# A diagonal recurrence in a decoder step: turning back on GpSimd, turned inputs in PSUM, gate products between the outputs

**Profiler page.** How to read it: one execution, slowest core, us unless ns; L and a number is a source line. 1 busy time by engine, 2 the same in 40 slices (tenths; PEclk the granted TensorE clock), 3 DMA queues, 4 the chain that set the end, 5 groups by cost and what they waited for, 6 DMA issues and landing times.

```text
span 819.6 us, 12794 instructions
## 1 busy us (share of the span) xinstructions
PE 782.9 (96%) x5245; PEld 705.5 (86%) x5245; DVE 498.1 (61%) x776; ACT 426.9 (52%) x587; POOL 245.9 (30%) x97
## 2 busy tenths in 40 slices
PE   7897899999999999999998989999999999999995
PEld 5696789999999999999986878788888898888974
DVE  5999634231122111129665754578899898898885
ACT  5562325344444443463833333356867678587573
POOL 5000024775875977469830000102020100000000
PEclk9999899999999999999999999999999999999999
DMA  9519036425535452464369203698999899899701
GB/s 371 156 52 66 9 103 256 163 103 200 194 122 206 160 201 104 179 241 146 128 231 349 85 28 122 187 331 313 369 371 382 296 386 354 296 327 369 247 1 54
DMA packets 41467, 169.17 MB, mean 206 GB/s; under 512 B 13005, under 2 KB 14312, under 8 KB 33856
## 3 DMA queue, kind: packets, MB, share of 16 engines
q1 hardware_dynamic: 33488, 160.72, 53.6%
q10 hardware_dynamic: 6000, 1.57, 2.9%
q0 software_dynamic: 1920, 6.05, 2.6%
HBM read 159.92 MB, written 8.40 MB: 205 GB/s over the span
## 4 chain that ended last, share of the span: by engine, by line
PE 57%; DVE 17%; POOL 12%; issue 11%; ACT 3%; POOLq 0%; DVEq 0%; ACTq 0%
POOL w_lo L613 12%; PE pair L1741 6%; PE pair L1742 6%; PE pair L1743 6%; PE pair L2224 6%; PE pair L2219 5%; PE pair L2220 5%; PE pair L1775 4%; DVE m_lo L1092 3%; PE pair L2265 3%; PE pair L2266 3%; PE pair L2269 3%; PE pair L2285 2%; ACT m_hi L926 1%; PE pair L2092 1%
## 5 line engine op out<-in xcount | busy, mean ns | idle before, releaser
L613 POOL TENSOR_TENSOR w_lo<-ring,w_hi 128x2048 fp32r<-128x2048 f32 (+1 forms) x72 | 218.6, 3058 | 102.6 <-ACT w_hi L787 102.6
L1092 DVE TENSOR_TENSOR m_lo<-ring,m_hi 128x1792 fp32r<-128x1792 f32 (+1 forms) x120 | 195.0, 1647 | 31.9 <-ACT m_hi L926 30.6
L926 ACT CAST m_hi<-ring 128x1792 fp32r<-128x1792 f32 (+1 forms) x120 | 165.7, 1398 | 66.6 <-PE pair L2224 55.2
L1741 PE MATMUL pair<-x_hi,w_hi 128*128 128x280 f32 x544 | 160.1, 294 | 0.6 <-POOL w_lo L613 0.5
L1742 PE MATMUL pair<-x_lo,w_hi 128*128 128x280 f32 x544 | 158.5, 291 | 0.0
L1743 PE MATMUL pair<-x_hi,w_lo 128*128 128x280 f32 x544 | 158.5, 291 | 0.0
L787 ACT CAST w_hi<-ring 128x2048 fp32r<-128x2048 f32 x45 | 85.7, 1905 | 62.5 <-PE pair L1743 62.5
L1741 PEld LDWEIGHTS pair<-x_hi,w_hi 128*128 128x128 f32 x544 | 102.5, 188 | 4.0 <-DVE work L1362 2.2
L1742 PEld LDWEIGHTS pair<-x_lo,w_hi 128*128 128x128 f32 x544 | 102.3, 188 | 0.1
L1743 PEld LDWEIGHTS pair<-x_hi,w_lo 128*128 128x128 f32 x544 | 102.2, 188 | 0.0
L2219 PE MATMUL pair<-m_hi,xg_hi 128*128 128x448 f32 x256 | 94.9, 371 | 0.9 <-ACT xg_lo L961 0.9
(11 more groups left out here) (374 smaller groups left out, 1265.5 us busy)
## 6 DMA issues: line engine op xcount, KB each, us to landing
ring<-in_main SPq DMA_DIRECT2D x58, 1024.0 KB, 4.8
ring<-in_up SPq DMA_DIRECT2D x64, 896.0 KB, 6.4
ring<-in_down SPq DMA_DIRECT2D x56, 512.0 KB, 5.8
work<-in_sgla SPq DMA_DIRECT2D x8, 512.0 KB, 4.0
out_glas<-work SPq DMA_DIRECT2D x8, 512.0 KB, 2.9
xT<-in_xT SPq DMA_DIRECT2D x1, 1120.0 KB, 5.3
token_rows<-xtok_hi POOLq DMA_DIRECT2D x1, 1056.0 KB, 8.6
token_rows<-xtok_lo POOLq DMA_DIRECT2D x1, 1056.0 KB, 12.3
```

The source lines that it names most:

```text
L613: last = nc.gpsimd.tensor_tensor(w_lo[i % 3][:, t, :], ring[:, i % RAW, :].rearrange("p (t m) -> p t m", m=P)[:, t, :], w_hi[i % 3][:, t, ...
L926: nc.scalar.copy(m_hi[n % NHI][:, 0:size], ringf[:, at_:at_ + size]).then_inc(hi_ready, 1)
L1092: v.tensor_tensor(m_lo[:, at_:at_ + size], ringf[:, at_:at_ + size], m_hi[n % NHI][:, 0:size].bitcast(F32), ALU.subtract).then_inc(lo_read ...
L1741: mm(out, wh, hi, start=start, stop=False)
```

**Starting point.**

- time, median of 3 runs: 824.32 us (820.89 to 826.3)
- span of the profiled execution: 819.6 us
- TensorE busy: 782.9 us (96%)
- VectorE busy: 498.1 us (61%)
- ScalarE busy: 426.9 us (52%)
- GpSimd busy: 245.9 us (30%)
- share of the chain that ended last: PE 57%, DVE 17%, POOL 12%, issue 11%, ACT 3%

**Task.**

```python
def s5_mix(u, h0_re, h0_im, a_re, a_im, log_dt, b_re, b_im, c_re, c_im, d_skip):
    ...
    lb_re, lb_im, bb_re, bb_im = s5_discretize(a_re, a_im, log_dt, b_re, b_im)
    bu_re = jnp.einsum('gnp,btgp->btgn', bb_re, ug)
    bu_im = jnp.einsum('gnp,btgp->btgn', bb_im, ug)
    ...
    ac_re, ac_im, hr, hi = lax.associative_scan(s5_combine, (el_re, el_im, bu_re, bu_im), axis=1)
    ...
    y = (jnp.einsum('gpn,btgn->btgp', c_re.astype(jnp.float32), hr)
         - jnp.einsum('gpn,btgn->btgp', c_im.astype(jnp.float32), hi))
    y = y.reshape(Bn, T, D_SSM) + d_skip.astype(jnp.float32) * uf
...
    y_a = pool_mix(u_full, start_pos, n_past, w_pool, pool_scale)
    y_b, hr, hi = s5_mix(u_b, h0_re, h0_im, a_re, a_im, log_dt, b_re, b_im, c_re, c_im, d_skip)
    z = jax.nn.gelu(y_b)
    y_b = z * jax.nn.sigmoid(z @ w_glu + b_glu)
    h = h + jnp.concatenate([y_a, y_b], axis=-1) @ w_out
    h = h + swiglu(rmsnorm(h, norm_ffn), w1, w3, w2)
```

**Patch.** Turning back of blocks 0 to 2 is moved to GpSimd; block 3 stays on VectorE. `turn_in` writes its result over the chunk inputs in PSUM (`rot`), and `scan` reads it there; the scans write two alternating tiles, the second of them in the place of `sig`. TensorE's chunk inputs of a later block therefore wait for a scan (`scanned`) and no longer for the products of `turn_in`. On TensorE the first part of block 0's outputs goes ahead of the last chunk inputs, the first gate product of each column goes ahead of the outputs of blocks 2 and 3, and the pooling products keep their place before the last gate products. A one-column Sigmoid stands behind the Gelus on ScalarE. Lines that only rename a semaphore are left out.

```diff
@@ -158,8 +158,9 @@
         uS = region(ST, UW)
         toep = region(ST, P)
         hP = region(2, ST * (VW + 1)).rearrange("p x (j m) -> p x j m", j=ST)
-        turned = region(2, STEP * NSTEP).rearrange("p x (j m) -> p x j m", j=4)
+        turned = [region(2, 4 * NSTEP).rearrange("p x (j m) -> p x j m", j=4)]
         sig = region(2, T)
+        turned.append(sig.rearrange("p a b -> p (a b)")[:, 0:8 * NSTEP].rearrange("p (x j m) -> p x j m", x=2, j=4))
         cblk = region(2, ST, 32)
         bcmp = region(2, ST, 16)
         ccmp = region(2, ST, 16)
@@ -172,8 +173,9 @@
         cP = ringx[:, 4096:8192].rearrange("p (j x d c) -> p j x d c", j=ST, x=2, d=4)
         bP = ringx[:, 8192:12288].rearrange("p (j x d c) -> p j x d c", j=ST, x=2, d=4)
         scr0 = sq[:, :, :].rearrange("p a b -> p (a b)")
-        rotA, rotB, backC, backS = (
+        poolC, poolS, rotB, backC = (
             scr0[:, 8 * NSTEP * n:8 * NSTEP * (n + 1)].rearrange("p (x j m) -> p x j m", x=2, j=4) for n in range(4))
+        backS = rotB
         ycat = region(DC, T)
         upad = region(NG, 16 + NPROMPT)
         z = region(4, T)
...
@@ -601,9 +604,21 @@
             nc.gpsimd.memset(toep, 0.0)
             nc.gpsimd.memset(upad[:, :, 0:16], 0.0)
             nc.gpsimd.memset(hP[:, :, :, NSAMP:NSAMP + 1], 0.0).then_inc(zeroed, 1)
-            pool.wait_ge(hs_ready, 1)
+
+            for b in range(3):
+                full = [P, 2, 4, NSTEP]
+                c, s = (bc(turnT[:, x, 4 * b:4 * b + 4].unsqueeze(1), full) for x in range(2))
+                h = hP[:, :, 4 * b:4 * b + 4, NSAMP + 1:]
+                pool.wait_ge(scanned, b + 1)
+                if b:
+                    pool.wait_ge(h_pool, b)
+                nc.gpsimd.tensor_tensor(poolC, turned[b % 2], c, ALU.mult)
+                nc.gpsimd.tensor_tensor(poolS, turned[b % 2], s, ALU.mult).then_inc(pool_link, 1)
+                pool.wait_ge(pool_link, b + 1)
+                nc.gpsimd.tensor_tensor(h[:, 0], poolC[:, 0], poolS[:, 1], ALU.subtract)
+                nc.gpsimd.tensor_tensor(h[:, 1], poolC[:, 1], poolS[:, 0], ALU.add).then_inc(h_pool, 1)
+            pool.wait_ge(hs_ready, 2)
             pool.dma_start(s5p_out, glast).then_inc(states_out, 16)
-            pool.wait_ge(hs_ready, 1)
             pool.dma_start(s5s_out, hS).then_inc(states_out, 16)
 
             def low_part(r, i, pieces=1):
...
@@ -766,6 +781,7 @@
             act.dma_start(pools_d, pbuf[:, :, :, 1:]).then_inc(pool_states, 16)
             for b in range(4):
                 outputs_gelu(b)
+            nc.scalar.activation(par[:, 19, 0:1], par[:, 0, 0:1], ACT.Sigmoid)
             for g in range(4):
                 act.wait_ge(dense_done, DENSE_POOL + g + 1)
                 nc.scalar.activation(ycat[:, g, :], banks[g % 2][:, 0:T], ACT.Copy,
...
@@ -1282,38 +1298,42 @@
                 full = [P, 2, 4, NSTEP]
                 vs = pairs[b % 2][:, :, 0:4 * VW].rearrange("p x (j m) -> p x j m", j=4)
                 c, s = (bc(turnT[:, x, 4 * b:4 * b + 4].unsqueeze(1), full) for x in range(2))
+                rot = pairs[b % 2][:, :, 0:4 * NSTEP]
                 dve.wait_ge(v_done, b + 1)
                 v.tensor_copy(buS[:, :, 4 * b:4 * b + 4, :], vs[:, :, :, NSTEP:VW])
-                v.tensor_tensor(rotA, vs[:, :, :, 0:NSTEP], c, ALU.mult)
-                v.tensor_tensor(rotB, vs[:, :, :, 0:NSTEP], s, ALU.mult).then_inc(v_used, 1)
-                dve.wait_ge(v_used, b + 1)
-                v.tensor_tensor(rotA[:, 0], rotA[:, 0], rotB[:, 1], ALU.add)
-                link(v.tensor_tensor(rotA[:, 1], rotA[:, 1], rotB[:, 0], ALU.subtract))
+                link(v.tensor_tensor(rotB, vs[:, :, :, 0:NSTEP], s, ALU.mult))
+                link(v.tensor_tensor(rot.rearrange("p x (j m) -> p x j m", j=4), vs[:, :, :, 0:NSTEP], c, ALU.mult))
+                v.tensor_tensor(rot[:, 0], rot[:, 0], rotB[:, 1].rearrange("p j m -> p (j m)"), ALU.add)
+                link(v.tensor_tensor(rot[:, 1], rot[:, 1], rotB[:, 0].rearrange("p j m -> p (j m)"), ALU.subtract))
 
             def scan(b):
                 m = magT[:, 4 * b:4 * b + 4].rearrange("p j m -> p (j m)")
+                if b >= 2:
+                    dve.wait_ge(h_pool, b - 1)
                 for x in range(2):
-                    last = v.tensor_tensor_scan(turned[:, x].rearrange("p j m -> p (j m)"), m,
-                                                rotA[:, x].rearrange("p j m -> p (j m)"), 0.0, ALU.mult, ALU.add)
-                link(last)
+                    last = v.tensor_tensor_scan(turned[b % 2][:, x].rearrange("p j m -> p (j m)"), m,
+                                                pairs[b % 2][:, x, 0:4 * NSTEP], 0.0, ALU.mult, ALU.add)
+                last.then_inc(scanned, 1)
 
             def turn_back(b):
                 full = [P, 2, 4, NSTEP]
                 c, s = (bc(turnT[:, x, 4 * b:4 * b + 4].unsqueeze(1), full) for x in range(2))
                 h = hP[:, :, 4 * b:4 * b + 4, NSAMP + 1:]
-                v.tensor_tensor(backC, turned, c, ALU.mult)
-                link(v.tensor_tensor(backS, turned, s, ALU.mult))
+                dve.wait_ge(scanned, b + 1)
+                v.tensor_tensor(backC, turned[b % 2], c, ALU.mult)
+                link(v.tensor_tensor(backS, turned[b % 2], s, ALU.mult))
                 v.tensor_tensor(h[:, 0], backC[:, 0], backS[:, 1], ALU.subtract)
-                v.tensor_tensor(h[:, 1], backC[:, 1], backS[:, 0], ALU.add).then_inc(h_ready, 1)
+                v.tensor_tensor(h[:, 1], backC[:, 1], backS[:, 0], ALU.add).then_inc(hs_ready, 1)
 
             skip_weights()
             for b in range(4):
                 turn_in(b)
                 scan(b)
-                turn_back(b)
-
+            turn_back(3)
+
+            dve.wait_ge(h_pool, 3)
             windows()
-            dve.wait_ge(h_ready, 4)
+            dve.wait_ge(hs_ready, 1)
             v.tensor_copy(glast.unsqueeze(3), hP[:, :, :, VW:VW + 1])
             shp = [P, ST, NSAMP]
             q = [scr[:, 128 * n:128 * n + 128].rearrange("p (a b) -> p a b", a=ST) for n in range(4)]
...
@@ -1824,7 +1844,7 @@
                     pe.wait_ge(w_copied, 4)
                     pe.wait_ge(u_copied, 2 * b + 1)
                     if b >= 2:
-                        pe.wait_ge(v_used, b - 1)
+                        pe.wait_ge(scanned, b - 1)
                 x, jj = divmod(i, 4)
                 j = 4 * b + jj
                 r = 2 if b >= 2 else 1
@@ -1838,12 +1858,13 @@
                 for i in range(8):
                     chunk_input(b, i)
 
-            def outputs(b):
-                if b == 0:
+            def outputs(b, parts=range(3)):
+                if b == 0 and 0 in parts:
                     pe.wait_ge(toep_ready, 2)
                     pe.wait_ge(c_powers, 1)
                 if b >= 2:
                     pe.wait_ge(z_ready, b - 1)
+
                 def step_outputs(jj, o, part):
                     j = 4 * b + jj
                     out = pairs[2][32 * jj:32 * jj + 32, b % 2, o * VW:(o + 1) * VW]
@@ -1852,13 +1873,16 @@
                     return mm(out, cP[:, j, part - 1, o, :], hP[:, part - 1, j, 0:VW], start=False,
                               stop=(part == 2 and o == STEP - 1))
 
-                for part in range(3):
-                    if part == 1:
-                        pe.wait_ge(h_ready, b + 1)
+                for part in parts:
+                    if part == 1 and b < 3:
+                        pe.wait_ge(h_pool, b + 1)
+                    elif part == 1:
+                        pe.wait_ge(hs_ready, 1)
                     for o in range(STEP):
                         for jj in range(4):
                             last = step_outputs(jj, o, part)
-                last.then_inc(y_done, 1)
+                if 2 in parts:
+                    last.then_inc(y_done, 1)
 
             def steps_one_and_half(k):
 
@@ -1886,13 +1910,27 @@
             project_in(6, steps_then_inputs)
             project_in(7, lambda k: chunk_input(1, k))
             chunk_inputs(2)
-            outputs(0)
+            outputs(0, (0,))
             chunk_inputs(3)
-            for b in range(1, 4):
-                outputs(b)
+            outputs(0, (1, 2))
+            outputs(1)
+
+            def gate_product(k):
+                pe.wait_ge(z_ready, k + 1)
+                for m in range(4):
+                    last = mm(pairs[m // 2][:, m % 2, 0:T], slot(W_GLU)[:, 4 * m + k, :], z[:, k, :],
+                              start=(k == 0), stop=(k == 3))
+                    if k == 3:
+                        last.then_inc(dense_done, 1)
 
             unit_loaded(W_GLU)
-            pe.wait_ge(v_used, 4)
+            pe.wait_ge(scanned, 4)
+            gate_product(0)
+            outputs(2)
+            outputs(3)
+            gate_product(1)
+            gate_product(2)
+
             def pool_products():
                 pe.wait_ge(late_loaded, 4 * 16)
```

(29 more changed lines are left out.)

**Forecast.** It took VectorE to set the time where the change acts, then TensorE: projection at 90.2 without stalls, near 93 with half the standstills, 5.5 us earlier and handed on to the end, so 818.8 us, range 814 to 823.5.

**Effect.** About level: a run takes 0.46% more time than it did.

| | before | after |
|---|---|---|
| time, median of 20 runs | 822.08 us (819.23 to 826.3) | 826.03 us (822.83 to 829.58) |
| ratio, after to before | | 1.0046, 95% interval 1.0034 to 1.0058 |
| span of the profiled execution | 819.6 us | 823.4 us |
| output projection starts (profiled execution) | 98.43 us | 101.52 us |
| TensorE stands still inside the outputs, waiting for nothing shown | 5.2 us | 10.2 us |

The change makes the kernel slower by 3.95 us, 0.3 to 0.6%. Most of it is there when the output projection starts, 3.09 us later than before, where the spans differ by 3.8 us.

What follows compares the result with a forecast made beforehand.

Steps and rivals of the forecast that it cites:

- VectorE keeps 3.7 us a block: In the scan blocks: with three turnings back gone, about 2.1 us each, VectorE still needs 3.7 us a block.
- GpSimd turns a block back in 3.6 us and keeps up: Turning back on GpSimd: about 3.6 us a block, priced from 1,632 elements a partition at 4.52 us for 2,048.
- The pooling windows start 6 us earlier: On VectorE after the blocks: it comes to the pooling windows about 6 us earlier, with 6.3 us of turning back removed.
- Then TensorE binds, with 14.2 us from the last scan to the projection, which starts at 90.2 if nothing stalls: TensorE after the last scan near 76: gate products 8.7, two blocks of outputs 1.8 each, pooling products 1.9 us.
- TensorE stood still 5.2 us with nothing to wait for, and half of that falls on the path: Inside TensorE's outputs: half of three standstills totalling 5.2 us now delays the projection, which starts near 93, 5.5 us earlier.
- What the stage saves is handed on to the end: From the output projection's start to the kernel's end: the stage's saving, 5.5 us, is passed on.
- Sigmoid's table load gives nothing more: At the output projection's start: no further gain, since its first products, on pooled rows, cover Sigmoid's table load.
- The rival in the prediction: Turning back on GpSimd: twice the price, VectorE's two-operand instructions blocked, TensorE's stalls grow; loses 5.5 us and 3 more, 827 us.

**Why the prediction was wrong.**

It forecast 5.5 us less (818.8 us), and 3.95 us more were measured (826.03 against 822.08). The main cause: TensorE stood still for 9.04 us in one piece, waiting for its own instructions. Their fetch was stuck among the packets of ScalarE's store of the samples' pooling states, which goes out in pieces of 60 B (4,640 packets with the small store beside it, from about 69.7 to 84 us). With that store taken from a tile without gaps and the change left as it is, the kernel took 814.47 us instead of 826.03 (ratio to the kernel before 0.9889 instead of 1.0046).

- "VectorE keeps 3.7 us a block": right, 3.71 measured.
- "GpSimd turns a block back in 3.6 us and keeps up": 4.2 us; it still kept up, since no scan waited for it. The price per element was taken from one long instruction, and the four short ones took 1.36, 1.34, 0.76 and 0.76 us.
- "The pooling windows start 6 us earlier": 4.4 us, at 79.95 instead of 84.34. VectorE waited 0.63 us for the second block's chunk inputs, and the block that stays on VectorE ran beside GpSimd's last one, so that its two products took 1.07 and 1.27 us instead of 0.72 each.
- "Then TensorE binds, with 14.2 us from the last scan to the projection, which starts at 90.2 if nothing stalls": with the gap-free store it started at 90.17. The order of the work is right, the match to 0.03 us is luck: the last scan ended at 76.6 instead of 76, and the work behind it took 13.6 us instead of 14.2. The 16 gate products, priced at 8.7 us from a stretch that ran in part at a granted clock of 0.50, took 7.8 us at 1.00.
- "TensorE stood still 5.2 us with nothing to wait for, and half of that falls on the path": this is the step that failed. It carried the standstill over as if it belonged to TensorE's own stream and had a fixed length, and put half of it, 2.6 us, on the path. It is the waiting time of a fetch, and its length depends on when the fetch is asked for. The kernel before passed that point soon after 68.0, and the packet came through at 70.5, at the head of the small packets. In the changed kernel TensorE waits for the second scan until 69.6 first; the packet then moved only from 79.8 to 84.0. The "issue" time, in which the profile shows nothing that TensorE waits for, grew from 5.2 to 10.2 us, and nearly all of it was on the path: the gate products could have started when the last scan ended, at 76.9, and started at 86.69.
- What the clock added: the granted clock stood at 0.50 after the pause. The rest of block 1's outputs and the first gate products took 1.73 and 3.48 us at that clock, which rose to 1.00 at 89.4, and 0.98 and 2.12 at 1.00 in the run with the gap-free store: 2.1 us more. From the end of the pause to the projection TensorE needed 16.5 us (85.03 to 101.52) against 15.3 (74.90 to 90.17), only 1.2 more, as the gap-free run waited 0.83 us for the last scan in between. The other 10.1 of the 11.35 us between the two starts are the later end of the pause.
- "What the stage saves is handed on to the end": right both ways, but for 0.9 us on top each time that no run accounts for. The projection came 3.09 us later and the time rose by 3.95; with the gap-free store it came 8.26 us earlier, and the time fell by 9.2 us against the kernel before, on the same chip.
- "Sigmoid's table load gives nothing more": not run by itself. TensorE waits nowhere in the projection, from its start to 131 us, in either trace.
- The rival in the prediction gave 827 us, from GpSimd at twice its price, blocked VectorE instructions and growing stalls of TensorE. It came near the measured 826.03 for another reason: GpSimd took 1.2 times its price, and no scan waited for it. The rival named the growth of the stalls but not its cause.

Three runs show that the late request is the cause and not a companion. With 16 useless products put ahead of the wait, so that TensorE is further in its program when it has to stop, the changed kernel lost nothing against the kernel before (ratio 1.0004, 0.9988 to 1.0020), though it gained nothing either: 6.1 us of such standstills were left. The kernel before, with nothing but a wait for the second scan added, showed the same pause of 9.19 us and took 825.62 us against 821.85 for itself on the same chip. And that wait together with the gap-free store took 821.19.

The Trainium skill, "Runtime: NRT & Kernel Launch", section "Instruction fetch mechanics", says that instructions come in blocks of 16 KiB, 256 of them, and that the sequencer fetches the next block over a DMA queue of its own while it executes the current one. The trace agrees: packets of 16 KB on the instruction queue, and with the extra products the pauses stand behind the 473rd, 601st and 729th weight load, 128 weight loads and as many matrix instructions apart. The Trainium skill also calls the cost of a block's boundary "mostly hidden". At the boundary behind the 473rd weight load 0.78 us of it showed in the changed kernel with the gap-free store, and 9.04 us with the old one; the measurement decides.

Not settled: why a queue of small packets holds up another queue's packet for some 10 us. No run separated the number of packets from their size. Nor is the packet's own transfer the whole wait: where an instruction packet came while the store's small packets still ran, TensorE went on 3.6 to 4.7 us behind its end (in the kernel before 71.6 to 75.2 and 79.5 to 84.2); where they were over or the store had none, 1.0 to 1.6 us behind it (in the changed kernel 84.0 to 85.0). What lies in between no trace shows.

**What to carry to other kernels.**

An "issue" pause inside a stretch of many short matrix instructions is a cost to be traced: look for the instruction queue's packets beside it, and for what else the DMA engines carry then. Its length is no constant of the stream, so it can't be carried over from one order of work to another. Before an order is made tighter around such a stretch, make stores with many short pieces gap-free first; here that was worth 0.2% before the change (1.9 us by the medians) and 1.6% after it, some 13 us, by the ratios to the kernel before (1.0046 and 0.9889).

**What the runs showed of the hardware.**

- In the kernel before, with TensorE held until 70.5 or 70.6, the next 16 KB of instructions began to move at 72.2 with the gap-free store and at 81.6 with the small pieces: 1.7 against 11.0 us, beside 4,640 packets that move only 0.28 MB. The Trainium skill, "DMA: Bandwidth & Descriptors", section "Queues, rings and completion order", says that a DMA engine takes turns between its queues packet by packet, a packet being at most 64 descriptors. By that alone the fetch would have come through within some 3 us; this is an estimate, with each small piece as a descriptor, 4,640 of them spread evenly over 16 engines in 14.4 us, so 50 ns a piece. In the changed kernel queue 8, which brings instructions, brought nothing from 68 to 79 us while queue 10, which carries the store, brought 4,214 packets, and the measurement decides.
- More work on TensorE made the changed kernel faster (16 extra products: 1.0046 to 1.0004 of the kernel before), because it moved the request for instructions ahead of the store's small packets: the instruction packet came at 70.1 instead of 79.8.
- VectorE's instructions with one operand in PSUM did not notice GpSimd. The timeline of the changed kernel has them beside GpSimd's products:

```profile
73.23 0.71 DVE L1304 TENSOR_TENSOR sq<-pair,work 128x544 f32<-128x544 f32 x1
73.94 1.36 POOL L615 TENSOR_TENSOR sq<-work 128x544 f32<-128x544 f32 x1
73.98 0.73 DVE L1305 TENSOR_TENSOR pair<-pair,work 128x544 f32<-128x544 f32 x1
```

In the kernel before they took 0.71 each. Those with two operands in SBUF did notice it: 1.07 and 1.27 us instead of 0.72, and GpSimd's instruction beside the second took 1.24 us instead of 0.76. The Trainium skill, "GPSIMD Engine Reference", section "Key points", says that GpSimd shares its SBUF interfaces with VectorE, with contention for instructions with two SBUF inputs; the trace agrees.
